# A transformer block on one Trainium2 core: where ScalarE copies the finished attention bank

## The chip, the core and the metric

The kernel runs on one core of a Trainium2 chip. A core has five engines that run their own instruction lists in order and meet at semaphores: TensorE (PE; PEld is its weight load), VectorE (DVE), ScalarE (ACT), GpSimd (POOL) and SyncE (SP, which issues most of the transfers). PE writes its products to PSUM, which attention uses as eight banks of 512 fp32 columns; DVE and ACT read PSUM and write SBUF. The metric is the device time of one execution in microseconds.

## The reference

The reference is one layer: a norm, one wide projection, three kinds of attention over 2048 tokens with heads of 64, an output projection, and a gated feed-forward part with a short convolution. Only attention is touched by the change. Cut to what the change works on, each head computes this for a block of 128 queries:

```
s = jnp.einsum('nbqgrd,nbkgd->ngrbqk', qb, kb, preferred_element_type=jnp.float32) * (hd ** -0.5)
s = jnp.where(mask, s + bias, -jnp.inf)
m = jnp.max(s, axis=-1)
p = jnp.exp(s - m[..., None])
den = jnp.sum(p, axis=-1)
o = jnp.einsum('ngrbqk,nbkgd->nbqgrd', p, vb.astype(jnp.float32))
o = o / den
```

Heads differ in which keys a query sees: compressed keys (kind k), folded neighbours (kind b, with strides 1, 4 and 16), a window of 128 (kind c), a window of 512 (kind w), and eight chosen blocks of 64 (kind s, computed over all earlier keys with the others masked).

## The kernel before, in words

`attend` treats attention as 36 units (one head of one kind each), in the order k b b six times, then six c, then w s six times. A unit has 16 tiles of 128 queries, so there are 576 tiles; four tiles in a row form a group, 144 groups g. All engines walk the same numbered steps n, one per tile (lines 1998, 2066 and 2225), each at its own pace, held together by semaphores alone.

What happens to a tile, by helper:

- `scores` (PE, lines 1928 and 1929): two products per piece of up to 512 keys into one of three PSUM banks `s_ps`.
- `bias` (DVE, line 2128): adds the table, takes the row maximum, writes the tile to SBUF (`w_small`, six buffers of up to 640 keys, or `w_big`, three wider ones). The maximum lands in `a_stats`.
- `weigh` (ACT, line 2043): the exponential in place, with the row sum; an ACTIVATE and, for most kinds, a small read of the accumulator.
- `turn` (PE, line 1940): transposes the 128x128 blocks into `a_t_ps`; `take` (ACT or DVE in turn, line 2032) copies each batch of up to four blocks to `a_turned_w`.
- `weigh_values` (PE, line 1973): once per group, at step 4g+6, sums values times turned weights of the four tiles in the single bank `ot_ps` and signals `summed`. Before it starts it waits until the bank's previous content has been taken (`ot_taken`).
- `take_out` (ACT, line 2051): copies `ot_ps` to `a_ot`, signals `ot_taken`; for kind c a small exponential of 4 columns follows (line 2057).
- `turn_out` (PE, line 1986): at step 4g+10 of PE, ahead of the value products of the next group, transposes `a_ot` into `a_on_ps`; DVE's `finish` scales and stores it.

Scores are made ahead of use. The planner (lines 1533 to 1541) gives each tile the step at which its scores are issued: five steps ahead for narrow tiles and two for wide ones, but not before the tile that had the same buffer has been turned; its exponential (`weigh_at`) stands one step behind. Where a group's blocks fill two batches, the scores of two tiles are issued at once, so the exponentials come in pairs, at steps 4g+7 and 4g+9, or 4g+8 and 4g+9, while the steps between have none.

ACT's body of a step is: exponentials of the step, then `take_out((n - 8) // 4)` in every step divisible by four, then the batches that close in the step.

Of the kernel before, what the change touches and what calls it, by code (L numbers as in the profile page):

```python
# [1473 lines left out]
def attend(nc, idt, z_parts, v_heads, gates, bias_b, bias_c, bias_s, bias_w, own_block, sinks, cmp_bias, pick_bias,  # L1474
# [86 lines left out]
    def value_steps(g):  # L1561

        unit = units[g // 4]
        mine = [(t, unit.tiles[t]) for t in range(4 * (g % 4), 4 * (g % 4) + 4)]
        every = [(kb, [t for t, kbs in mine if kb in kbs]) for kb in sorted({kb for _, kbs in mine for kb in kbs})]
        if unit.kind == "k":
            return [(kb, has, None) for kb, has in every]
        halves = []
        for half in range(2):
            some = [(kb, has, half) for kb, has in every if kb % 2 == half]  # L1570
            bare = [t for t, kbs in mine if all(kb % 2 != half for kb in kbs)]
            halves.append(some + [(None, [t], half) for t in bare])
        return [step for pair in zip_longest(*halves) for step in pair if step is not None]
# [11 lines left out]
    for g in range(N // 4):  # L1585
        sums.append(sums[-1] + len({half for _, _, half in value_steps(g)}))
# [10 lines left out]
    def through(u):  # L1597
        return piece0[(u + 1) * NT]

    with ExitStack() as ctx:  # L1600
# [81 lines left out]
        def weights(n):  # L1682
            width = len(units[n // NT].tiles[n % NT]) * P
            return (w_small if shared[n] else w_big)[:, slot[n], 0:width]

        def selection(g):

            return w_big[0:NS, 1 + g, :]

        def out_width(g):  # L1690
            return HD + 1 + NS if kind[g // 4] == "k" else 2 * HD
# [322 lines left out]
        def take(eng, e, some):  # L2014
            for b in some:
                batch = batches[b]
                if batch["eng"] != e:
                    continue
                g, count = batch["u"], len(batch["of"])
                eng.wait_ge(turned, b + 1)  # L2020
                if g is None:
                    g, q = batch["pick"]
                    out = selection(g)[:, q * 512:(q + 1) * 512].bitcast(F32R)
                    src = t_ps[0:NS, b % TB].rearrange("p i q -> p (i q)")
                    ins = eng.activation(out, src, ACT.Copy) if e == 0 else eng.tensor_copy(out, src)
                    ins.then_inc(taken[e], 1)
                    continue
                if g >= 2:
                    eng.wait_ge(summed, sums[g - 1])
                out = turned_w[:, g % 2, batch["place"]:batch["place"] + count, :]  # L2030
                src = t_ps[:, b % TB, 0:count, :]
                ins = eng.activation(out, src, ACT.Copy) if e == 0 else eng.tensor_copy(out, src)  # L2032
                ins.then_inc(taken[e], 1)

        @blk.scalar
        def _(act):
            def weigh(n):
                if len(units[n // NT].cuts(n % NT)) > 1:
                    act.wait_ge(peaked, tops[n])
                else:  # L2040
                    act.wait_ge(biased, piece0[n + 1])
                total = dens[:, n % 32:n % 32 + 1] if kind[n // NT] != "k" else None
                act.activation(weights(n), weights(n), ACT.Exp, bias=negm[:, n % 32:n % 32 + 1], scale=-1.0,  # L2043
                               accum_out=total).then_inc(weighed, 1)

            def take_out(g):
                act.wait_ge(summed, sums[g + 1])
                if g:
                    act.wait_ge(out_turned, g)
                w = out_width(g)  # L2050
                act.activation(ot[0:w, :], ot_ps[0:w, :], ACT.Copy).then_inc(ot_taken, 1)
                u = g // 4
                if kind[u] == "c":

                    act.wait_ge(out_done, g - 1)
                    at, h = (4 * g) % 32, units[u].h
                    act.activation(es[:, (4 * g) % 8:(4 * g) % 8 + 4], negm[:, at:at + 4], ACT.Exp,
                                   bias=sink[:, h:h + 1]).then_inc(es_done, 1)

            def mix_weights(t):  # L2060
                act.wait_ge(gap_done, t + 1)
                if t:
                    act.wait_ge(num_done, t)
                act.activation(mixw[:], gap[:], ACT.Exp, scale=-1.0).then_inc(mixw_done, 1)

            for n in range(N + 7):
                if n == 6:
                    act.wait_ge(gate_in, 16)
                    act.activation(gate[:], gate[:], ACT.Exp, scale=-1.0).then_inc(gexp_done, 1)
                if n - 1 in mix_steps:  # L2070
                    mix_weights(mix_steps.index(n - 1))
                if n == own_step:

                    act.wait_ge(own_in, 16)
                    act.wait_ge(scored, through(kind.index("w") - 1))
                    act.activation(k_lo[1][HD:HD + NS, :], w_big[HD:HD + NS, 0, :], ACT.Copy).then_inc(own_done, 1)
                if n < N:
                    for m in weigh_at[n]:
                        weigh(m)
                if n >= 8 and n % 4 == 0:  # L2080
                    take_out((n - 8) // 4)
                if n < N:
                    take(act, 0, closing[n])

        @blk.vector
        def _(dve):
# [1186 lines left out]
def layer(nc, x, g_mix_pre, g_mix_post, g_ffn_pre, g_ffn_post, w_z, w_v, pos_t, w1, b1_t, w2, sinks, w_out, w_ffn,  # L3273
# [15 lines left out]
    with ExitStack() as keep:  # L3289
# [30 lines left out]
        with ExitStack() as mid:  # L3320
            w_small = mid.enter_context(nc.sbuf_tensor("w_small", [P, SMALL, NARROW], F32))
            w_rows = [tile[:, a:a + D].bitcast(F32) for tile in (k0_hi, k0_lo) for a in (0, D)]
            first_o = low[:, 0, :].bitcast(F32).rearrange("p (k n) -> p k n", n=D)
            narrow = w_small[:].rearrange("p s n -> p (s n)")
            w_rows += [narrow[:, a * D:(a + 1) * D] for a in range(3)] + [near[:].rearrange("p s n -> p (s n)")[:, 0:D]]
            attend(nc, idt, z_parts, v_heads, gates, bias_b, bias_c, bias_s, bias_w, own_block, sinks, cmp_bias, pick,
                   kc_hi, kc_lo, vk, sel_t, parts, near_parts, o_heads, o_mid, low[:, 0:2, :],
                   (k0_hi[:], low[:, 2, :]), (k0_lo[:], low[:, 3, :]), near, w_small, qm, vs, wo_copy, wo_moved, w_rows, w_in, first_o, o_last, keys_in)
            mix_ffn(nc, idt, o_heads, o_mid, first_o, o_last, w_rows, w_in, x, g_mix_post, g_ffn_pre, g_ffn_post, x1, h2_rest, g_up,
                    w_ffn, conv_w, conv_b, kc_f[:].rearrange("p a g n -> p (a g n)"), vk[:].rearrange("p g n -> p (g n)"),  # L3330
                    near[:].rearrange("p s n -> p (s n)"), narrow, low[:], low_f[:],
                    [tile[:] for tile in (k0_hi, k0_lo, qm)], [tile[:] for tile in (k0_hi_f, k0_lo_f, qm_f)], values[:, 0:T], out)
# [58 lines left out]
```

## Time and profile before

| what | value |
|---|---|
| median of 3 runs | 3151.5 us (3148.58 to 3151.92) |
| profiled execution | 3153.93 us, of which the span of the trace is 3152.2 us |
| attention in the trace | about 720 to 1592 us |
| PE, DVE, ACT busy over the span | 97%, 65%, 47% |

The busy shares average over the projection, attention and feed-forward stages. Attention is the part where three engines hand each tile to one another several times, and its first part (kinds k, b and c, to about 1096 us) has short steps of about one microsecond, its second part (w and s) long ones.

### The profile page before, as it was taken

To read this page: it belongs to the slowest core of one execution; us is meant where nothing else is said; L and a number is where in the kernel's file an instruction comes from. 1 tells how busy PE (TensorE), PEld (TensorE's weight loads), DVE (VectorE), ACT (ScalarE), POOL (GpSimd) and SP (SyncE) were. 2 spreads that over 40 slices of the span, in tenths; PEclk is the share of its full clock that TensorE was granted. 3 is DMA by queue.
4 is the path that set the end of the run, shared out by engine and by line. 5 is a ranking of instruction groups with operands and counts; after the bars stand their busy time and mean duration, and the time that the engine had idled before them with its cause. 6 is when DMAs were issued, how large, how long until landed. Compare 5 with 4: busy or idle time off the path is not lost. (4 is left out here: it accounts for less than half of the span.)

```text
span 3152.2 us, 44863 instructions
## 1 busy us (share of the span) xinstructions
PE 3048.0 (97%) x16138; PEld 2482.5 (79%) x16138; DVE 2063.1 (65%) x3931; ACT 1468.7 (47%) x2657; POOL 1202.5 (38%) x840
## 2 busy tenths in 40 slices
PE   8999999999888999999999999999999999999998
PEld 8888888887767766766678778888888788888887
DVE  5565565556768977877744687777555477777343
ACT  5332443236767866666633444444434344444332
POOL 2444244310000024442110198888110688885010
PEclk9999999999999999999999999999999999999999
DMA  4464545376666623431144522221565222223553
GB/s 142 163 187 144 176 156 172 124 209 224 240 222 240 184 69 83 134 89 43 61 114 126 170 87 81 90 84 67 187 218 186 97 83 92 81 80 113 185 196 107
DMA packets 274811, 433.90 MB, mean 138 GB/s; under 512 B 125760, under 2 KB 178240, under 8 KB 261568
## 3 DMA queue, kind: packets, MB, share of 16 engines
q1 hardware_dynamic: 265600, 395.70, 38.1%
q0 software_dynamic: 8992, 35.33, 3.4%
q8 instruction: 131, 2.15, 0.3%
q14 instruction: 88, 0.72, 0.1%
HBM read 312.51 MB, written 126.84 MB: 139 GB/s over the span
## 5 line engine op out<-in xcount | busy, mean ns | idle before, releaser
L1111 PE MATMUL z_banks<-ops,z_area 128*128 128x512 f32 x1720 | 434.1, 391 | 3.2 <-DVE z_area L858 3.2
L3194 PE MATMUL f_banks<-f_wt 128*128 128x512 f32 x1776 | 406.1, 389 | 0.0
L3194 PEld LDWEIGHTS f_banks<-f_wt 128*128 128x128 f32 x1776 | 333.3, 188 | 69.2
L1111 PEld LDWEIGHTS z_banks<-ops,z_area 128*128 128x128 f32 x1720 | 322.9, 188 | 70.3 <-DVE z_area L858 3.6
L2564 POOL TENSOR_TENSOR f_wt<-f_wt_f,f_wt 128x1024 fp32r<-128x1024 f32 x132 | 316.1, 2418 | 64.6 <-ACT f_wt L2695 59.1
L2043 ACT ACTIVATE w_small<-w_small,a_stats 128x128 f32<-128x128 f32 (+3 forms) x510 | 256.2, 516 | 90.5 <-DVE a_stats L2128 63.2
L3165 PE MATMUL f_banks<-low,f_wt 128*128 128x512 f32 x704 | 274.0, 389 | 0.0
L2986 DVE SCALAR_TENSOR_TENSOR near<-w_small,vk,near 128x1024 f32<-128x1024 f32 x88 | 231.2, 2628 | 1.7
L2128 DVE CUSTOM_DVE_ANT_0 w_small<-a_s_ps,near 128x128 f32<-128x128 f32 (+2 forms) x456 | 164.5, 392 | 89.2 <-PE a_s_ps L1929 79.1
L1973 PE MATMUL a_ot_ps<-a_turned_w,vs 128*64 128x256 f32 (+3 forms) x1452 | 221.3, 428 | 0.0
L3165 PE MATMUL f_banks<-f_oo,f_wt 128*128 128x512 f32 x704 | 217.0, 390 | 2.5 <-ACT kc_f L2729 1.2
L1940 PE MATMUL a_t_ps<-idt,w_small 128*128 128x128 f32 x1092 | 212.8, 280 | 5.0 <-DVE a_turned_w L2032 2.6
L2032 ACT ACTIVATE a_turned_w<-a_t_ps 128x512 f32<-128x512 f32 (+3 forms) x255 | 137.1, 545 | 149.1 <-PE a_t_ps L1940 149.1
L2986 DVE SCALAR_TENSOR_TENSOR w_small<-w_small,vk 128x1024 f32<-128x1024 f32 x88 | 158.2, 1798 | 66.5 <-ACT w_small L2755 66.5
L2997 DVE TENSOR_TENSOR f_wt<-f_wt_f,f_wt 128x512 fp32r<-128x512 f32 x88 | 60.8, 691 | 205.1 <-ACT f_wt L2768 204.8
L3130 PE MATMUL f_banks<-f_wt,f_oo 128*128 128x512 f32 x768 | 179.3, 392 | 1.4 <-DVE f_wt L2527 1.4
L1973 PEld LDWEIGHTS a_ot_ps<-a_turned_w,vs 128*64 128x64 f32 x1452 | 106.2, 137 | 93.1 <-issue 75.8
L2760 ACT ACTIVATE near<-near 128x1024 f32<-128x1024 f32 x44 | 46.8, 1063 | 268.2 <-DVE near L2986 268.2
L2032 DVE COPY a_turned_w<-a_t_ps 128x512 f32<-128x512 f32 (+3 forms) x255 | 158.8, 624 | 17.9 <-PE a_t_ps L1940 16.0
L1111 PE MATMUL z_banks<-low,z_area 128*128 128x512 f32 x560 | 168.4, 390 | 1.5 <-DVE z_st_lo L923 1.5
L2765 ACT ACTIVATE f_wt<-f_wt_f 128x1024 fp32r<-128x1024 f32 x74 | 78.3, 1058 | 195.4 <-DMA f_wt_f<-in_w_ffn 195.3
L3130 PEld LDWEIGHTS f_banks<-f_wt,f_oo 128*128 128x128 f32 x768 | 142.8, 188 | 31.6 <-DVE f_wt L2527 2.7
(306 smaller groups left out, 7079.4 us busy)
## 6 DMA issues: line engine op xcount, KB each, us to landing
low<-z_parts SPq DMA_DIRECT2D x46, 1024.0 KB, 6.2
f_wt_f<-in_w_ffn SPq DMA_DIRECT2D x74, 512.0 KB, 4.1
z_area_f<-in_w_z SPq DMA_DIRECT2D x54, 512.0 KB, 5.1
f_raw_f<-in_w_ffn SPq DMA_DIRECT2D x22, 1024.0 KB, 4.8
f_wt_f<-in_w_ffn SPq DMA_DIRECT2D x22, 1024.0 KB, 5.3
g_up<-near SPq DMA_DIRECT2D x44, 512.0 KB, 2.6
f_wt_f<-g_up SPq DMA_DIRECT2D x88, 256.0 KB, 4.3
z_parts<-z_st_hi SPq DMA_DIRECT2D x68, 256.0 KB, 2.3
```

Of the source, the lines that this page charges most:

```text
L1111: last = pe.matmul(banks[:, bank, :], w[:, c * P:(c + 1) * P], rows[:, c * 512:(c + 1) * 512], start=(first and c == 0 and q == 0), stop=( ...
L1940: ins = pe.transpose(t_ps[:, b % TB, i, :], weights(n)[:, x * P:(x + 1) * P], idt[:])
L1973: ins = pe.matmul(ot_ps[lines, at:at + count * P], values, rows, start=(x == mine[0]), stop=(x == mine[-1]), skip_group_check=True)
L2032: ins = eng.activation(out, src, ACT.Copy) if e == 0 else eng.tensor_copy(out, src)
L2043: act.activation(weights(n), weights(n), ACT.Exp, bias=negm[:, n % 32:n % 32 + 1], scale=-1.0, accum_out=total).then_inc(weighed, 1)
L2128: dve.tensor_tensor_reduce(weights(n)[:, a:z], s_ps[:, c % SB, 0:z - a], table[:, at + a:at + z], -0.125, floor, ALU.add, ALU.min, low).th ...
L2564: pool.tensor_tensor(a_lo(n, first, count), src, a_hi(n, first, count).bitcast(F32), ALU.subtract)\
L2765: act.activation(hi, raw, ACT.Copy).then_inc(wdh_done, 1)
L2986: dve.scalar_tensor_tensor(out=acc[b], in0=u[:, b, i:HALF + i], scalar=cw[:, b, i, j:j + 1], in1=acc[b], op0=ALU.mult, op1=ALU.add).then_i ...
L3130: last = pe.matmul(mix[:, k, n * 512:(n + 1) * 512], oo[:, k, part, c, :], w_part(w, c)[:, n, :], start=(c == 0 and i == 0), stop=(c == DC ...
L3165: last = pe.matmul(banks[:, 4 * (n % 2) + bank, :], w[:, c * P:(c + 1) * P], rows[:, c * 512:(c + 1) * 512], start=(first and c == 0 and x ...
L3194: last = pe.matmul(banks[:, 2 * t + n, :], g[:, tok], w[:, n, :], start=(d == 0 and x == 0), stop=(d == NF - 1 and x == 2))
```

## The change

`take_out` of group g moves from step 4g+8, where it stood behind the step's exponentials and ahead of its batch copies, to the end of step 4g+7. So on ACT's list it passes the exponentials of step 4g+8, where that step has any. Nothing is added or removed.

```diff
                 if n < N:
                     for m in weigh_at[n]:
                         weigh(m)
-                if n >= 8 and n % 4 == 0:
-                    take_out((n - 8) // 4)
                 if n < N:
                     take(act, 0, closing[n])
+                if n >= 7 and n % 4 == 3:
+                    take_out((n - 7) // 4)
```

PE's, DVE's, POOL's and SP's lists are the same as before. On ACT 69 of the 144 copies change place: 22 pass two exponentials of narrow tiles (kinds k, b and c), 47 pass one exponential (at the step from c to w, and in w and s). The other 75 stand at steps without exponentials and keep their place among ACT's instructions.

Two places, on ACT. First a head of kind b with stride 4, before; `a_turned_w<-a_t_ps` is a batch copy, `w_small` rows are exponentials, `a_ot<-a_ot_ps` is the moved copy:

```order
L2032 ACTIVATE a_turned_w<-a_t_ps 128x512
L2043 ACTIVATE w_small,a_stats<-w_small,a_stats 128x256 x2
L2051 ACTIVATE a_ot<-a_ot_ps 128x512
L2043 ACTIVATE w_small,a_stats<-w_small,a_stats 128x128
L2043 ACTIVATE w_small,a_stats<-w_small,a_stats 128x256
```

And the same stretch of ACT's list now:

```order
L2032 ACTIVATE a_turned_w<-a_t_ps 128x512
L2051 ACTIVATE a_ot<-a_ot_ps 128x512
L2043 ACTIVATE w_small,a_stats<-w_small,a_stats 128x256 x2
L2043 ACTIVATE w_small,a_stats<-w_small,a_stats 128x128
L2043 ACTIVATE w_small,a_stats<-w_small,a_stats 128x256
```

The copy has passed two exponentials of 256 columns and stands right behind the batch copy.

Second, on ACT, the start of a head of kind s, before (`a_w_big` rows are exponentials of wide tiles, `a_mixw` is a small weight for another part):

```order
L2032 ACTIVATE a_turned_w<-a_t_ps 128x256
L2032 ACTIVATE a_turned_w<-a_t_ps 128x512
L2043 ACTIVATE a_w_big,a_stats<-a_w_big,a_stats 128x768
L2051 ACTIVATE a_ot<-a_ot_ps 128x512
L2032 ACTIVATE a_turned_w<-a_t_ps 128x128
L2064 ACTIVATE a_mixw<-a_gap 128x12
```

And now:

```order
L2032 ACTIVATE a_turned_w<-a_t_ps 128x256
L2032 ACTIVATE a_turned_w<-a_t_ps 128x512
L2051 ACTIVATE a_ot<-a_ot_ps 128x512
L2043 ACTIVATE a_w_big,a_stats<-a_w_big,a_stats 128x768
L2032 ACTIVATE a_turned_w<-a_t_ps 128x128
L2064 ACTIVATE a_mixw<-a_gap 128x12
```

The copy has passed one exponential of 768 columns; the batch copy behind the two keeps its place.

## Rows read from the trace of the kernel before

**Rows 1.** Page, part 1: busy us, share and instructions of each engine.
```profile
PE 3048.0 (97%) x16138; PEld 2482.5 (79%) x16138; DVE 2063.1 (65%) x3931; ACT 1468.7 (47%) x2657; POOL 1202.5 (38%) x840
```

**Rows 2.** Waits of PE, 740 to 1096 us: total us, times, longest us.
```profile
PE a_s_ps L1928 <- DVE a_stats L2128: 14.6, 25, 2.3
PE a_on_ps L1986 <- ACT a_ot L2051: 9.9, 21, 0.5
```

**Rows 3.** Timeline of PE, kind b: start us, duration us, [idle before <- releaser].
```profile
898.92 0.38 PE L1973 MATMUL a_ot_ps<-a_turned_w,a_blank 128*64 128x128 f32 x2
...
899.80 0.28 PE L1929 MATMUL a_s_ps<-low 128*128 128x256 f32 x1
899.92 0.27 PE L1940 MATMUL a_t_ps<-idt,w_small 128*128 128x128 f32 x1
...
900.71 0.73 PE L1940 MATMUL a_t_ps<-idt,w_small 128*128 128x128 f32 x5
901.98 0.66 PE L1986 MATMUL a_on_ps<-idt,a_ot 128*128 128x128 f32 x4 [0.53 <-ACT a_ot L2051]
```

**Rows 4.** Timeline of ACT, the same stretch.
```profile
898.35 0.57 ACT L2032 ACTIVATE a_turned_w<-a_t_ps 128x512 f32<-128x512 f32 x1
900.35 0.51 ACT L2043 ACTIVATE w_small<-w_small,a_stats 128x256 f32<-128x256 f32 x1 [1.42 <-DVE a_stats L2128]
...
901.36 0.57 ACT L2051 ACTIVATE a_ot<-a_ot_ps 128x512 f32<-128x512 f32 x1
901.83 0.39 ACT L2043 ACTIVATE w_small<-w_small,a_stats 128x128 f32<-128x128 f32 x1
```

**Rows 5.** Timeline of PE and ACT at a copy that ACT waited for.
```profile
914.10 1.02 PE L1973 MATMUL a_ot_ps<-a_turned_w,vk 128*97 128x512 f32 x2
...
915.16 0.60 ACT L2051 ACTIVATE a_ot<-a_ot_ps 97x512 f32<-97x512 f32 x1 [0.85 <-PE a_ot_ps L1973]
```

**Rows 6.** Timeline of DVE, the stretch of rows 3.
```profile
899.88 0.42 DVE L2128 CUSTOM_DVE_ANT_0 w_small<-a_s_ps,near 128x256 f32<-128x256 f32 x1 [0.67 <-PE a_s_ps L1929]
...
900.58 0.56 DVE L2032 COPY a_turned_w<-a_t_ps 128x384 f32<-128x384 f32 x1
```

**Rows 7.** Timeline of ACT and DVE in a head of kind c.
```profile
1030.88 0.51 ACT L2043 ACTIVATE w_small<-w_small,a_stats 128x256 f32<-128x256 f32 x1 [0.64 <-DVE a_stats L2128]
...
1032.36 0.28 ACT L2057 ACTIVATE a_es<-a_stats,a_sink 128x4 f32<-128x4 f32 x1
1032.55 0.50 ACT L2043 ACTIVATE w_small<-w_small,a_stats 128x256 f32<-128x256 f32 x1
...
1033.56 0.48 DVE L2128 CUSTOM_DVE_ANT_0 w_small<-a_s_ps,near,a_nsink 128x256 f32<-128x256 f32 x1 [0.62 <-PE a_s_ps L1929]
```

**Rows 8.** Windows, five heads of kind c: length, busy PE, PEld, DVE, ACT.
```profile
1003.10:1076.90 73.80, 71.69 (x595) 58.72 (x595) 69.09 (x261) 63.89 (x220) 3.33 (x4) 1.00 0.57 191
```

**Rows 9.** Waits of PE and PEld, 1096 to 1580 us (kinds w, s).
```profile
PE a_t_ps L1940 <- ACT a_turned_w L2032: 8.3, 13, 1.7
...
PE a_on_ps L1986 <- ACT a_ot L2051: 0.3, 1, 0.3
...
PEld a_on_ps L1986 <- ACT a_ot L2051: 2.6, 7, 0.6
```

**Rows 10.** Timelines of ACT and PE in heads of kind s.
```profile
1230.25 1.79 ACT L2043 ACTIVATE a_w_big<-a_w_big,a_stats 128x1792 f32<-128x1792 f32 x1 [0.86 <-DVE a_stats L2132]
...
1233.15 0.33 PE L1940 MATMUL a_t_ps<-idt,a_w_big 128*128 128x128 f32 x1 [0.39 <-ACT a_turned_w L2032]
...
1241.73 0.55 PE L1940 MATMUL a_t_ps<-idt,a_w_big 128*128 128x128 f32 x3 [1.73 <-ACT a_turned_w L2032]
```

**Rows 11.** Timelines of ACT and PE at the start of two such heads.
```profile
1122.61 0.94 ACT L2043 ACTIVATE a_w_big<-a_w_big,a_stats 128x768 f32<-128x768 f32 x1
...
1123.69 0.55 PE L1940 MATMUL a_t_ps<-idt,a_w_big 128*128 128x128 f32 x3
...
1205.45 0.94 ACT L2043 ACTIVATE a_w_big<-a_w_big,a_stats 128x768 f32<-128x768 f32 x1 [3.48 <-DVE a_stats L2132]
```

**Rows 12.** Windows: length, busy PE, PEld, DVE, ACT, POOL, then PE's granted clock.
```profile
973.40:977.00 3.60, 3.60 (x27) 3.33 (x28) 2.44 (x12) 2.69 (x13) 0.50 (x1) 0.63 0.38 87
```

## Prediction

> **What bounds the kernel now.** I read the page first: PE is busy 97% of the span, and the share is no less in attention than elsewhere, so only time in which PE stands still can be won [rows 1]. Next the waits of PE in the first part of attention (kinds k, b, c). Two lines carry nearly all of it: PE waits 14.6 us in 25 places for DVE's biased scores, and 9.9 us in 21 places for `a_ot`, the copy that is moved [rows 2]. I then looked at where the 21 stand: each is at one of the 22 copies that pass two exponentials, none at a copy that keeps its place.
>
> Last I read one of them on three engines. PE's value products for the group end at 898.92 + 0.38 = 899.30 [rows 3]. ACT has been free since 898.35 + 0.57 = 898.92, and does nothing until 900.35, because the next thing on its list is an exponential whose scores are not biased yet (idle 1.42, released by DVE) [rows 4]. It runs two exponentials, and only at 901.36 the copy whose source has been ready for two microseconds. PE has finished the turns of its step at 900.71 + 0.73 = 901.44 and idles 0.53 for the copy [rows 3]. So the wait is one of order on ACT, not of ACT's speed.
>
> **What one stall is worth.** Matmuls overlap: one that waits for nothing starts 0.16 before the shown end of the one ahead (899.92 against 899.80 + 0.28) [rows 3]. Without the wait the turn of the output would start at 901.44 - 0.16 = 901.28, not at 901.98: 0.70 each, that is the shown idle plus 0.16.
>
> **The moved copy, narrow tiles.** In its new place the copy waits for `summed` with the exponentials behind it in ACT's list. How soon it follows is shown where ACT already waits there: PE's products end at 914.10 + 1.02 = 915.12, the copy starts at 915.16 [rows 5]. Put at 899.30 + 0.04 = 899.34, it lets the next instruction start 0.47 later (901.36 to 901.83 [rows 4]), at 899.81, and the exponential cannot start before 900.35 anyway. The cover is the 1.42 that ACT waits for DVE; if the cover were gone each copy would hold up its exponentials by 0.47. The cover has a reason: the exponentials of that step belong to scores that PE issues behind the value products (the DVE row at 899.88, which waits for them) [rows 6], so their input cannot be ready before the copy's.
>
> What is late next: the value products behind the turned output would begin at about 901.28 + 0.66 - 0.16 = 901.78 [rows 3] and need DVE's batch copy, done at 900.58 + 0.56 = 901.14 [rows 6]. So nothing else is late by then. DVE and ACT follow PE's scores and shift with them.
>
> Sum over the 21: 9.9 + 21 x 0.16 = 13.3 us [rows 2].
>
> **Kind c.** Five of the 21 lie here, and the cover is thinner: ACT waits 0.64 for DVE, and the copy brings its small exponential with it, 0.47 + (1032.55 - 1032.36 = 0.19) = 0.66 [rows 7]. The exponentials slip by some hundredths. The larger doubt is DVE: it is busy 69.09 of 73.80 us over five heads, 13.82 of 14.76 each, leaving 0.94 idle, of which 0.62 is the wait right behind the stall that goes [rows 7, 8]. Taking 0.6 out of a head leaves DVE 13.82 of 14.16 busy. The five are worth 5 x 13.3 / 21 = 3.2; they may give anything from nothing to that. I take four fifths, as the DVE idle that goes with the stall is as long as the stall: 0.6 us off, 12.7 left.
>
> **Wide tiles, gains.** In kinds w and s, and at the step into them, 47 copies pass one exponential. PE waits for `a_ot` little: 0.3 once in the matmul rows, 2.6 in seven places in the weight loads [rows 9]. Between 0.3 + 0.16 = 0.5 and 2.6 I take 1.0, nearer the matmul row, since weight loads run ahead. The copy also stands ahead of a batch copy that PE waits for. Where ACT idles ahead of the exponential (0.86 at 1230.25), the copy now fits into that idle and the batch copy comes 0.47 earlier, which would remove the 0.39 at 1233.15 [rows 10]. PE waits for ACT's batch copies 8.3 us in 13 places [rows 9]; three are of the kind at 1241.73 (1.7 each, far from any copy) [rows 10], the other ten stand right behind one. They add up to 8.3 - 3 x 1.7 = 3.2, with overlap 3.2 + 10 x 0.16 = 4.8. Bounds: 0 and 4.8; I take half, 2.4, because DVE's batches alternate with ACT's and can be late next.
>
> **Wide tiles, costs.** Here exponentials are only one step ahead, so a copy put before one can hold up PE. At 1123.69 PE turns the tile whose exponential ends at 1122.61 + 0.94 = 1123.55 and ACT had no idle ahead of it: that turn comes 0.47 later [rows 11]. There are six such places, one per head of kind s; in every second one ACT idles 3.48 ahead of the exponential and the copy costs nothing [rows 11]. Three at 0.47 are 1.4. Bounds: 0 and, were all 47 exposed, 47 x 0.47 = 22.1. I take 1.4.
>
> A rule that speaks against the change is that a wait on ACT holds up all behind it. The Trainium skill says it in "TensorE: Matmul & The Clock Gate", section "Architectural detail: the array is 16× 32×32, not 1× 128×128": ScalarE's queue is strict first-in first-out. The trace agrees: the copy of rows 4 was ready and stood behind a waiting exponential for two microseconds. For the length of the copy "ScalarE: Activation LUTs", section "What ACT_TABLE_LOAD costs", gives 186 ns + 0.833 ns per column less about 93 ns of overlap, an estimate of 0.52 for 512 columns against 0.47 measured; by it the three exposed places would cost 1.6 and all 47 24.4.
>
> **Sum.** 12.7 + 1.0 + 2.4 - 1.4 = 14.7 us won. The profiled execution took 3153.9, so 3139.2 in its terms; it lies 2.4 above the median of the runs, so 3136.8 in theirs: I predict 3137. PE's later stages wait for attention alone, so the gain should arrive at the end whole.
>
> **Rivals.**
>
> A, the wait moves into the exponentials. If in the narrow part the copy starts later than I think, the exponentials behind it slip and PE waits for weights to turn in place of the output. For: PE turns the first of the two tiles right behind its exponential (end 900.86, turns from 900.71 on) [rows 3, 4]. Against: the copy would have to start after 900.35 - 0.47 = 899.88, over half a microsecond behind its source [rows 3 to 5]. Half of 12.7 and none of the wide part: 3151.5 - 6.4 = 3145.1. Chance 0.16.
>
> B, slower. ACT's list in w and s becomes the limit: every copy ahead of an exponential delays it by 0.47, and PE, one step behind, waits each time: 3151.5 - 12.7 + 22.1 = 3160.9. It decides from the point at which 27 of the 47 delay PE (27 x 0.47 = 12.7). Against: ACT idles ahead of many of these exponentials, as at 1230.25 and 1205.45 [rows 10, 11]. Chance 0.04.
>
> C, no change. PE meets a next wait of the same length at each place, from DVE, for which it already waits in 25 places [rows 2]: 3151.5. Against: DVE itself idles for PE at the stall (0.67, 0.62) [rows 6, 7]. Chance 0.06.
>
> D, all of it: 13.3 + 2.6 + 4.8 = 20.7 and no cost, 3130.8. Chance 0.04.
>
> **How the numbers follow.** My forecast holds 0.70, with a band of its own from 3133 to 3141: the kind c term, the wide terms, and PE's clock. That clock fell to its lower level, 1.2 GHz, for part of one stretch (a mean of 0.63) after PE had waited 2.3 us for DVE [rows 2, 12]; shifted times may bring one such stretch more or less, (1 - 0.63) x 3.60 = 1.3 us each. The range holds the forecast and A and leaves out B, C and D: 3132 to 3147. A change under 0.2%, 6.3 us, could not be told from none, so faster begins below 3145.2: the forecast, D and a little over half of A, 0.83. Same: C and the rest of A, 0.13. Slower: B, 0.04.
>
> **What would show it.** In the profile after, the line PE `a_on_ps` <- ACT `a_ot` should fall from 9.9 to under 1 us before the start of w, the copies should show idle time released by `a_ot_ps` in these places, and the exponentials behind them should keep theirs, shortened. PE's wait for `w_small` growing by several us would be A; PE waiting for `a_w_big` in w and s for over 10 us would be B. That the `a_ot` wait is gone and attention is no shorter would be C.

## The result, and the profile after

The changed kernel takes 3130.89 us in the median of six runs (3128.01 to 3135.27); the kernel before takes 3150.34 on the same chip (six runs, 3147.96 to 3151.92). The ratio is 0.9939, with an interval of 0.9928 to 0.9949: 19.5 us faster, where 14.5 were forecast. The time, forecast at 3137, lies 1.1 us below the low end of the range, which is less than the scatter: the interval of the ratio reaches up to 3134.3. Of the 6.1 us between forecast and time 1.2 is the median of the kernel before, 3151.5 in the three runs that the forecast started from and 3150.3 in six. The direction and the place of the gain were right; the rest is that the sum came out too small.

The profiled execution of the kernel after took 3128.01 us with a span of 3126.2, that is 26 us less than the profiled one of before. Not all of that is the change: the lists outside attention are the same, yet the two executions differ there by 6.4 us. What the change does is read from the time between the first and the last turn of an output tile on PE (`turn_out`, line 1986). The groups of this line, of the kernel before and then of the kernel after (durations in ns as min/median/max, then the first and the last start in us):

```profile
L1986 PE MATMUL a_on_ps<-idt,a_ot x576: 244/273/441, 735.3 to 1589.2; 128*128 128x128 f32 x156, 97*128 97x97 f32 x36
```

```profile
L1986 PE MATMUL a_on_ps<-idt,a_ot x576: 243/273/369, 732.6 to 1566.9; 128*128 128x128 f32 x156, 97*128 97x97 f32 x36
```

That is 853.9 us before and 834.3 after: 19.6 less, which is the 19.5 of the medians. A second profiled execution of the changed kernel gave 834.3 again. I call this time the stretch below. Because the 576 turns stand in the same order in every kernel here, their starts can also be set side by side group by group, and the difference of two kernels grows in steps that show which group won or lost what. The two executions of the changed kernel agree in these steps to 0.03 us from the second group on. Where TensorE's clock falls in one of two executions, the step shows that too (last section).

The page, part 1, of the kernel after, answers to [rows 1]:

```profile
PE 3034.3 (97%) x16138; PEld 2477.9 (79%) x16138; DVE 2061.7 (66%) x3931; ACT 1473.2 (47%) x2657; POOL 1204.1 (39%) x840
```

PE's share is 97% as before; a gain of 0.6% does not show in a share. It shows in the waits of PE in the narrow part, 740 to 1096 us, which answer to [rows 2] (total us, times, longest us):

```profile
PE a_s_ps L1928 <- DVE a_stats L2128: 14.6, 25, 2.3
PE a_t_ps L1995 <- DVE a_turned_w L2205: 5.8, 6, 1.0
...
PE a_t_ps L1940 <- ACT w_small L2043: 0.6, 3, 0.2
PE a_t_ps L1940 <- ACT a_turned_w L2032: 0.3, 1, 0.3
```

The line for `a_ot`, 9.9 us in 21 places, is gone, and the largest wait, for DVE's biased scores, is the same 14.6 in 25 places. Rival A would have shown in the line for `w_small`; it holds 0.6 us, and 0.7 before.

One stall, read again on three engines at the group of [rows 3, 4, 6]. ACT after (start us, duration us, idle before and its releaser):

```profile
887.30 0.57 ACT L2032 ACTIVATE a_turned_w<-a_t_ps 128x512 f32<-128x512 f32 x1
888.02 0.60 ACT L2051 ACTIVATE a_ot<-a_ot_ps 128x512 f32<-128x512 f32 x1
888.99 0.51 ACT L2043 ACTIVATE w_small<-w_small,a_stats 128x256 f32<-128x256 f32 x1 [0.37 <-DVE a_stats L2128]
```

The copy stands ahead of the exponential and starts 0.09 after its source (887.55 + 0.38 = 887.93 below). The exponential still waits 0.37 for DVE where it waited 1.42, so it is not delayed. PE after, the same stretch:

```profile
887.55 0.38 PE L1973 MATMUL a_ot_ps<-a_turned_w,a_blank 128*64 128x128 f32 x2
...
889.35 0.73 PE L1940 MATMUL a_t_ps<-idt,w_small 128*128 128x128 f32 x5
889.91 0.60 PE L1986 MATMUL a_on_ps<-idt,a_ot 128*128 128x128 f32 x4
890.45 1.08 PE L1973 MATMUL a_ot_ps<-a_turned_w,vs 128*64 128x256 f32 x8
```

The turn of the output now starts 0.17 before the shown end of the turns ahead of it (889.35 + 0.73 = 890.08), and it lasts 0.60 where it lasted 0.66 behind the wait [rows 3]. DVE after:

```profile
888.52 0.42 DVE L2128 CUSTOM_DVE_ANT_0 w_small<-a_s_ps,near 128x256 f32<-128x256 f32 x1 [0.67 <-PE a_s_ps L1929]
...
890.55 0.17 DVE L2149 COPY a_oh<-a_stats 128x8 f32<-128x8 f32 x1 [0.23 <-PE a_on_ps L1986]
```

DVE still idles 0.67 for PE's scores, as in [rows 6], and 0.23 for the turned output. So DVE is not late anywhere here: this rules out rival C for kind b.

Kind c, which answers to [rows 7]. ACT after:

```profile
1014.71 0.58 ACT L2051 ACTIVATE a_ot<-a_ot_ps 128x512 f32<-128x512 f32 x1
1015.18 0.29 ACT L2057 ACTIVATE a_es<-a_stats,a_sink 128x4 f32<-128x4 f32 x1
1015.44 0.51 ACT L2043 ACTIVATE w_small<-w_small,a_stats 128x256 f32<-128x256 f32 x1
```

ACT no longer idles ahead of this exponential, where it waited 0.64 [rows 7]: the copy and its small exponential fill that time, as foreseen.

The five heads between the turns of groups 71 and 91, which answer to [rows 8] (length, then busy PE, PEld, DVE, ACT):

```profile
988.40:1058.90 70.50, 70.50 (x597) 58.72 (x596) 68.92 (x259) 64.44 (x221) 3.33 (x4) 1.00 0.61 202
```

The five heads take 70.50 us where they took 73.80: 3.30 less, 0.66 a head. PE is busy 70.50 of 70.50, without one wait, and DVE 68.92 of it, 98%. The idle time of PE that went is 73.80 - 71.69 = 2.11; the other 1.19 is PE's busy time, 0.24 a head, though it does the same work. Shown busy time thus holds time that a wait cost.

In the wide part the waits of PE, 1080 to 1560 us, answer to [rows 9]:

```profile
PE a_t_ps L1940 <- DVE a_turned_w L2032: 5.4, 14, 0.7
PE a_t_ps L1940 <- ACT a_turned_w L2032: 5.2, 4, 1.7
PE a_s_ps L1928 <- DVE a_peak L2128: 2.4, 6, 0.5
PE a_t_ps L1940 <- ACT a_w_big L2043: 1.5, 6, 0.3
PE a_on_ps L1986 <- ACT a_ot L2051: 0.7, 1, 0.7
```

PE's wait for ACT's batch copies fell from 8.3 us in 13 places to 5.2 in four, of which three are the 1.6 to 1.7 us that lie far from any copy; with one just ahead of this window (1079.36, below) it is 5.5 in five. The wait for `a_w_big` is 1.5 in six places (0.6 in two before): far from the 10 us that were to show rival B. The 0.7 for `a_ot` is group 142, one of those whose copy kept its place.

Group by group the stretch lost 14.8 us up to group 94 at steps next to moved copies, 0.6 where the clock fell in the execution of before and not in this one, and 4.2 from group 95 on: 19.6.

### The profile page after: what moved, and what is told of

It reads as the page before. It is cut to its first block and busy times, and to the rows that moved or that the text cites. A ratio compares the mean times of both kernels' runs of the same rounds, so it can differ in the third digit from the quotient of the medians.

```text
span 3126.2 us, 44863 instructions
## 1 busy us (share of the span) xinstructions
PE 3034.3 (97%) x16138; PEld 2477.9 (79%) x16138; DVE 2061.7 (66%) x3931; ACT 1473.2 (47%) x2657; POOL 1204.1 (39%) x840
```

## Experiments

Each experiment edits the same few lines of ACT's loop (2077 to 2083). Two moves to be told apart are the narrow copies (groups 0 to 94, which pass two exponentials) and the wide ones (95 to 143, which pass one). The edits are shown against the changed kernel unless said otherwise, without a rewriting of the loop over the exponentials that does the same as before.

**The narrow copies alone**

```diff
-                if n < N:
-                    take(act, 0, closing[n])
-                if n >= 7 and n % 4 == 3:
+                if n >= 8 and n % 4 == 0 and not ((n - 8) // 4 < 95):
+                    take_out((n - 8) // 4)
+                take(act, 0, closing[n] if n < N else [])
+                if n >= 7 and n % 4 == 3 and ((n - 7) // 4 < 95):
                     take_out((n - 7) // 4)
```

> The copy moves for groups 0 to 94 only (kinds k, b, c: the 22 copies that pass two narrow exponentials); from group 95 on it stays at its old place. Theory 1 (order on ACT; each stall is worth its shown idle plus 0.16 of overlap plus 0.06 because the output turn itself is shorter when PE does not wait, 0.66 to 0.60): 22 stalls give 14.9 us, and PE's output turns, first to last start, span 853.9 - 14.9 = 839 us (0.6 less if no clock fall lies in it). Theory 2 (the forecast's sizes were right, 12.7 here, and the rest of the measured 19.5 is TensorE's clock at its lower level less often): the stretch shrinks by 12.7. Theory 3 (the wide part carries the surplus): 12.7 here and about 7 in the other half.

Measured: 3134.79 us against 3150.08, ratio 0.9947 (0.9934 to 0.9959), that is 15.3 less; the stretch is 838.6, also 15.3 less. The waits of PE, 740 to 1084 us:

```profile
PE a_s_ps L1928 <- DVE a_stats L2128: 14.6, 25, 2.3
...
PE a_on_ps L1986 <- ACT a_ot L2051: 0.3, 1, 0.3
```

The 0.3 is group 95, the first of the wide copies. Every step of a narrow group is the same as in the changed kernel to 0.01 us; here too 0.6 of the 15.3 is the fall of the clock that the execution of before had. So the stalls of PE for `a_ot` gave 14.7 of the 19.0 us that the moved copies won, over three quarters, against the 12.7 of theories 2 and 3.

**The wide copies alone** (the same edit with the two conditions exchanged)

> The copy moves for groups 95 to 143 only (47 copies that pass one exponential); before that it stays. Theory 1: 4.3 to 4.8 us won, from batch copies that come 0.47 earlier and nine small stalls, and the three exposed exponentials cost about 0.1 each, not 0.47. Theory 2: 2.0 us. The rival that ACT's strict order makes this half slower: 0 or a loss.

Measured: 3146.45 against 3150.08, ratio 0.9987 (0.9978 to 0.9996), 3.6 less; the stretch is 850.0, 3.9 less. The clock fell in this execution at 0.4 more cost than in that of before; the wide groups by themselves won 4.2, step for step those of the changed kernel but for some hundredths. With the narrow part that makes 15.3 + 3.6 = 18.9 of the 19.5 of the whole, so the two halves add up and do not depend on each other. The waits of PE, 1095 to 1580 us:

```profile
PE a_t_ps L1940 <- ACT a_turned_w L2032: 5.5, 5, 1.7
...
PE a_t_ps L1940 <- ACT a_w_big L2043: 1.5, 6, 0.3
```

The fall of the wait for ACT's batches and the small rise for `a_w_big` are there without any narrow move.

**The narrow copy between the two exponentials** (against the kernel before)

```diff
-                    for m in weigh_at[n]:
-                        weigh(m)
+                for i, m in enumerate(weigh_at[n] if n < N else []):
+                    weigh(m)
+                    if i == 0 and n % 4 == 0 and 8 <= n < 388:
+                        take_out((n - 8) // 4)
-                if n >= 8 and n % 4 == 0:
+                if n >= 8 and n % 4 == 0 and not (n < 388 and weigh_at[n]):
                     take_out((n - 8) // 4)
```

> In the 22 narrow places the copy stands between the two exponentials instead of ahead of both; the wide half keeps the old place. The copy then comes about 0.5 us earlier than before. Theory 1: each stall loses 0.5 of its 0.65 to 0.75, 22 x 0.5 = 11 us won, and PE still shows a little idle for a_ot, most in kind b with stride 4. A rival, that only a copy ahead of all exponentials helps because the exponentials behind it are late in turn: under 5 us.

Measured: 3139.29 against 3150.08, ratio 0.9965 (0.9952 to 0.9979), 10.8 less; the stretch is 10.4 less, of which 0.2 is a fall of the clock at less cost. The steps are 0.49 at 19 of the 22 moved groups, about the time of the one exponential that the copy passed (891.43 to 891.94), where the whole move gives 0.65 to 0.76. ACT and PE of this kernel:

```profile
891.43 0.51 ACT L2043 ACTIVATE w_small<-w_small,a_stats 128x256 f32<-128x256 f32 x1 [0.93 <-DVE a_stats L2128]
...
891.94 0.58 ACT L2051 ACTIVATE a_ot<-a_ot_ps 128x512 f32<-128x512 f32 x1
```

```profile
891.79 0.73 PE L1940 MATMUL a_t_ps<-idt,w_small 128*128 128x128 f32 x5
892.57 0.66 PE L1986 MATMUL a_on_ps<-idt,a_ot 128*128 128x128 f32 x4
```

The turn starts as soon as the copy ends (891.94 + 0.58 = 892.52), and PE shows only 0.05 of idle (891.79 + 0.73 = 892.52 to 892.57). Yet the whole move wins another 0.26 here. A wait that the trace shows as nearly nothing costs the overlap as well: 0.05 + 0.16 + 0.06 = 0.27.

**Kind c alone** (the same edit for groups 72 to 94)

> The copy moves in kind c alone (groups 72 to 94, five of them change place). Theory 1 (DVE's idle in a head goes with PE's stall): 0.65 per head, 3.2 us, and no PE wait is left in that stretch. Rival (DVE, 94% busy there, is the bound): at most 1 us, with PE waiting for DVE's scores instead.

Measured: 3145.51 us in one run; the stretch is 851.1, 2.8 less. The five steps are 0.59 and 0.06 each, 3.2 together; 0.4 went the other way at group 64, where the clock fell in both executions, in this one at more cost. The waits of PE, 1000 to 1076 us, hold one line:

```profile
PE a_on_ps L1986 <- ACT a_ot L2051: 0.4, 1, 0.4
```

That is the copy of group 71, which lies outside. The theory that DVE would hold a head of kind c back falls.

**The narrow copies one step earlier still**

```diff
-                if n >= 7 and n % 4 == 3:
-                    take_out((n - 7) // 4)
+                if n >= 6 and n % 4 == 2 and (n - 6) // 4 < 95:
+                    take_out((n - 6) // 4)
+                if n >= 7 and n % 4 == 3 and (n - 7) // 4 >= 95:
+                    take_out((n - 7) // 4)
```

> In the narrow part every copy (groups 0 to 94) moves one step further ahead, to the end of step 4g+6, so it also passes the exponentials of step 4g+7; the wide part is as in the changed kernel. Theory 1 (the move is free only while its source is ready before the inputs of what stands behind it): the exponentials of step 4g+7 have their scores before the value products end, so they now queue behind a waiting copy; PE waits for w_small where it did not, 0.3 to 0.8 us in the groups of kinds b and c with two blocks per tile, and the kernel is 5 to 20 us slower than the changed one. Rival (earlier is always as good or better): within 2 us of the changed kernel.

Measured: 3132.66 against 3151.01, ratio 0.9939 (0.9926 to 0.9953). Against 3131.62, the changed kernel on the same chip, that is 1 us more, which the scatter of the runs does not tell from none; the stretch is 837.0, 2.7 more, of which 1.7 is a fall of the clock. I had expected 5 to 20; the time is what the rival forecast, but not for its reason, since earlier is not as good everywhere. A head of kind c loses 0.35 to 0.5, four heads of kind b (stride 1) lose 0.2 to 0.3 at one group each and two more 0.3 and 0.4 (groups 32 and 68), and the groups without exponentials in their step win back 0.07 to 0.23 each. ACT of this kernel in kind c:

```profile
1029.92 0.60 ACT L2051 ACTIVATE a_ot<-a_ot_ps 128x512 f32<-128x512 f32 x1 [0.36 <-PE a_ot_ps L1973]
1030.42 0.29 ACT L2057 ACTIVATE a_es<-a_stats,a_sink 128x4 f32<-128x4 f32 x1
1030.61 0.50 ACT L2043 ACTIVATE w_small<-w_small,a_stats 128x256 f32<-128x256 f32 x1
```

Its waits of PE, 985 to 1068 us:

```profile
PE a_t_ps L1940 <- ACT w_small L2043: 1.2, 5, 0.2
```

Here ACT waits 0.36 for the bank with ready exponentials behind it, and PE waits for these, 1.2 us in five places. This is the mechanism of rival A, made on purpose, and the cost of a copy put too early. The Trainium skill says in "TensorE: Matmul & The Clock Gate", section "Architectural detail: the array is 16× 32×32, not 1× 128×128", that ScalarE's queue is strictly first-in first-out; these rows agree, and so does the exponential that stands behind the waiting copy.

**The six exposed places back**

```diff
-                if n < N:
-                    take(act, 0, closing[n])
-                if n >= 7 and n % 4 == 3:
+                if n >= 8 and n % 4 == 0 and not ((n - 8) // 4 not in range(99, 144, 8)):
+                    take_out((n - 8) // 4)
+                take(act, 0, closing[n] if n < N else [])
+                if n >= 7 and n % 4 == 3 and ((n - 7) // 4 not in range(99, 144, 8)):
                     take_out((n - 7) // 4)
```

> As the changed kernel, but the six copies ahead of the first wide exponential of a kind s head (groups 99, 107, ... 139) are back at the old place. Forecast's price: 3 x 0.47 = 1.4 us won back. Theory 1 after the result: three give back 0.11 to 0.14 each and three lose 0.06 each, so about 0.2 us; PE's waits for a_w_big fall from 1.5 to about 0.6 us and its waits for DVE's batch copies rise by as much.

Measured: 3131.44 us in one run; the stretch is 834.0, 0.3 less. Group 99 wins 0.17 and the one behind it gives back 0.07, group 131 wins 0.20, group 115 nothing, and the three with idle ahead nothing. PE's wait for `a_w_big` falls back from 1.5 us to 0.6. The price of the exposed exponentials was about 0.3, not 1.4.

**What the experiments pointed to.** Groups 99, 115 and 131 at the old place and group 142, which waits 0.7, one step earlier:

```diff
+                if n >= 8 and n % 4 == 0 and (n - 8) // 4 in (99, 115, 131):
+                    take_out((n - 8) // 4)
...
-                if n >= 7 and n % 4 == 3:
-                    take_out((n - 7) // 4)
+                if n == 574 or n >= 7 and n % 4 == 3 and (n - 7) // 4 not in (99, 115, 131, 142):
+                    take_out(n // 4 - 1)
```

> As the changed kernel, with the three copies that cost (groups 99, 115, 131) at the old place and group 142's copy a step earlier, where ACT has no exponentials left and its source is ready 2 us before. Theory 1: 0.3 us from the three and 0.7 + 0.2 from the stall at group 142, 1.2 us less than the changed kernel between first and last output turn; too little for the timing to tell.

Measured: 3130.93 against 3151.01, ratio 0.9933 (0.992 to 0.9945). The steps came: 99 wins 0.17, 131 0.20, and 142 0.87, of which 143 gives back 0.38. A fall of the clock took 0.6 of it again in the profiled execution; its stretch is 834.2. In time it can't be told from the changed kernel, which ran beside it:

> The changed kernel once more, on the chip of the runs beside it. Theory 1: the stretch between the first and the last output turn is 834 us again, and each of the 22 stalled groups is shorter by the same 0.59 to 0.81 us; what differs between executions lies outside, in the places where TensorE's clock is at its lower level.

Measured: 3131.62 (3129.73 to 3134.37), ratio 0.9938 (0.9924 to 0.9951), stretch 834.3.

Last, the same with 16 groups of kinds k and b taken one step earlier, those that won when all narrow copies went there (against the edit just shown):

```diff
-                if n == 574 or n >= 7 and n % 4 == 3 and (n - 7) // 4 not in (99, 115, 131, 142):
-                    take_out(n // 4 - 1)
+                early = (11, 13, 23, 25, 35, 37, 47, 49, 51, 53, 55, 57, 59, 61, 63, 69, 142)
+                if n > 6 and (n % 4 == 2 and n // 4 - 1 in early or n % 4 == 3 and n // 4 - 1 not in early + (99, 115, 131)): take_out(n // 4 - 1)
```

> The copy's place chosen per group: end of step 4g+6 for 16 groups of kinds k and b whose next batch ACT copies itself (there the copy a step earlier gained 0.07 to 0.22 us each in e5_early), the old place for groups 99, 115 and 131, step 4g+6 for group 142, and the changed kernel's place for all others. If those steps carry over one by one: 2.5 us from the 16 and 0.8 from the other four, 831 us between first and last output turn and 3.3 us under the changed kernel. Rival (the gains of e5_early were PE catching up on what it lost elsewhere, so they go when nothing is lost): 0.8 us alone.

Measured: 3129.1 (3125.38 to 3132.75) against 3151.26, ratio 0.9924 (0.9911 to 0.9938). All 16 groups gave their 0.07 to 0.23, 2.6 us together, but the clock fell twice in the profiled execution and took 3.2 back, so its stretch is 833.9. It is the lowest median of all, and its interval overlaps that of the changed kernel; whether it beats it stays open.

## Why the prediction was right and where it was wrong

**The cause was right.** ACT had a copy whose source was ready and kept it behind exponentials that waited for DVE. The line of 9.9 us is gone, nothing took its place, and moving the narrow copies alone gives 15.3 of 19.5.

**Four terms of the sum were mis-sized.** They made 14.7; the steps at the moved copies make 19.0. The price of a stall was 1.5 too small, kind c had 0.6 taken off for nothing, the wide costs were 1.4 where 0.25 was measured, and the wide gains 3.4 where 4.45 was measured.

**What one stall is worth was mis-sized.** The step "0.70 each, that is the shown idle plus 0.16" left out 0.06: the turn behind a wait lasts 0.66 and in flow 0.60, and the next products follow sooner by that. Measured, the nine stalls with 0.53 of idle gave 0.76 each, the twelve with 0.42 to 0.43 gave 0.65. For 21 that is 1.3 more. The 22nd copy, of group 28, gave another 0.21, though the matmul rows show no wait there. PE before:

```profile
836.77 0.27 PE L1940 MATMUL a_t_ps<-idt,w_small 128*128 128x128 f32 x1
837.04 0.66 PE L1986 MATMUL a_on_ps<-idt,a_ot 128*128 128x128 f32 x4
```

The turn starts at the very end of the one ahead (836.77 + 0.27), with no idle time, but without the overlap of 0.16 and with the length of 0.66: 0.22 by the corrected price.

The weight loads do show it, and they show the right price of the others as well, which the prediction did not read: of these rows it used only those of the wide part [rows 9]. PEld before, at group 28 and at the stall of [rows 3]:

```profile
837.04 0.20 PEld L1986 LDWEIGHTS a_on_ps<-idt,a_ot 128*128 128x128 f32 x2 [0.22 <-ACT a_ot L2051]
...
901.98 0.42 PEld L1986 LDWEIGHTS a_on_ps<-idt,a_ot 128*128 128x128 f32 x4 [0.77 <-ACT a_ot L2051]
```

The waits of PEld for `a_ot` in the narrow part, before (740 to 1096 us) and after (740 to 1081 us):

```profile
PEld a_on_ps L1986 <- ACT a_ot L2051: 15.8, 27, 0.8
```

```profile
PEld a_on_ps L1986 <- ACT a_ot L2051: 0.8, 5, 0.2
```

That is 15.0 us less in 22 places fewer, the 22 copies, where 14.8 was won; one by one 0.77 shown gave 0.76, and 0.22 gave 0.21. The matmul rows of the same wait held 9.9.

The Trainium skill states in "Perfetto Trace Analysis", section "Tensor Engine Instruction (MATMUL, LD_WEIGHTS)", that the end of a TensorE instruction is computed by the profiler and not observed. No run here can show that by itself; what the rows show is that PE's busy time in five heads of kind c fell by 1.19 us with the same work in it, so the idle time of the matmul rows alone is too small a price for a wait.

**Kind c was mis-sized.** "I take four fifths" took 0.6 off. All five came whole, 3.2. DVE is busy 68.92 of 70.50, so it is close to being the limit, but it is not the limit yet: PE is busy the whole time. Together the narrow part is 12.7 + 1.3 + 0.2 + 0.6 = 14.8, as measured.

**The wide costs were mis-sized.** "Three at 0.47 are 1.4" took each delay of an exponential for a delay of all that follows. ACT after at the place of [rows 11], group 99:

```profile
1103.66 0.59 ACT L2051 ACTIVATE a_ot<-a_ot_ps 128x512 f32<-128x512 f32 x1
1104.14 0.94 ACT L2043 ACTIVATE a_w_big<-a_w_big,a_stats 128x768 f32<-128x768 f32 x1
```

Four places of PE after in the wide part, of which the two in the middle belong here:

```profile
1079.36 0.55 PE L1940 MATMUL a_t_ps<-idt,w_small 128*128 128x128 f32 x3 [0.32 <-ACT a_turned_w L2032]
...
1105.22 0.55 PE L1940 MATMUL a_t_ps<-idt,a_w_big 128*128 128x128 f32 x3 [0.24 <-ACT a_w_big L2043]
...
1106.07 0.49 PE L1940 MATMUL a_t_ps<-idt,a_w_big 128*128 128x128 f32 x3
...
1214.55 0.41 PE L1940 MATMUL a_t_ps<-idt,a_w_big 128*128 128x128 f32 x2 [0.25 <-DVE a_turned_w L2032]
```

The copy now starts right behind a batch copy, the exponential behind it, and PE's turn at 1105.22 waits 0.24 for that, as foreseen. But before, the turn behind it waited as well, in the weight loads, for DVE's batch copy. Two rows of the weight loads before:

```profile
1117.68 0.42 PEld L1986 LDWEIGHTS a_on_ps<-idt,a_ot 128*128 128x128 f32 x4 [0.33 <-ACT a_ot L2051]
...
1124.80 0.20 PEld L1940 LDWEIGHTS a_t_ps<-idt,a_w_big 128*128 128x128 f32 x2 [0.36 <-DVE a_turned_w L2032]
```

After, the turn at 1106.07 waits for nothing. The new wait stands in place of an old one, and the step lost is 0.11 here, nothing at group 115 and 0.14 at 131, 0.25 together. Putting the copies back gave 0.3.

**The wide gains were mis-sized, by term.** Taken were 1.0 + 2.4 = 3.4; measured are 4.2 + 0.25 = 4.45.

- The wait for `a_ot` in the weight loads, as at 1117.68, was real time: its six places at groups 98, 106, 114, 122, 130 and 138 show 0.33 to 0.35 each and gave 0.25 to 0.28 each, 1.6. "Nearer the matmul row" was the wrong side. The one wait that the matmul rows showed, 0.3 at group 95, gave nothing: the step there won 0.47 and the next group gave 0.48 back, and PE now waits 0.32 at 1079.36 for ACT's batch copy. ACT's batch copy stands behind the moved copy and the exponential in either order, so it did not come earlier.
- Of the batch copies nine of "the other ten" went from the list, and the tenth, at group 141, fell from 0.63 to 0.17. But only four paid: the three at groups 97, 113 and 129 showed 0.30 each and gave 0.49 each, 1.5, and group 141 gave 0.35. The other six gave 0.05 or less each. So this term was worth 1.8, not 2.4. PE before, at groups 97 and 141, and then after, at group 141:

```profile
1111.31 0.55 PE L1940 MATMUL a_t_ps<-idt,w_small 128*128 128x128 f32 x3 [0.30 <-ACT a_turned_w L2032]
...
1565.09 0.33 PE L1940 MATMUL a_t_ps<-idt,a_w_big 128*128 128x128 f32 x1 [0.63 <-ACT a_turned_w L2032]
```

```profile
1546.45 0.33 PE L1940 MATMUL a_t_ps<-idt,a_w_big 128*128 128x128 f32 x1 [0.17 <-ACT a_turned_w L2032]
```

- At the place that the prediction named, 1233.15 [rows 10], nothing was won: the row at 1214.55 is what stands there now, 0.25 for DVE's batch. This is the reason that I gave for halving, and it holds there.
- A gain that no term had are the steps of 0.25 and 0.26 at groups 112 and 128, each the first of a head of kind w: a wait of PE for DVE's `a_peak`, 0.33 and 0.32 before, is gone there. What took it away was not traced. At group 112 it also went, with a step of 0.22, in the kernel with the copy between the exponentials, where no wide copy moved, so that one may not be due to the move. The last half microsecond of the 4.45 lies in steps of 0.07 and less.

**The sum.** 14.8 + 4.2 = 19.0, and 0.6 for the fall of the clock that this profiled execution lacked. Rival D named nearly this time (20.7 won), but by other terms: its narrow part was too small and its wide part too large. Rivals A, B and C are out by the waits shown above. The range's low end assumed that the doubtful terms would stay discounted; all but that of the batch copies went the other way together.

## What to carry to other kernels

On an engine that works its list in order, put a copy at the point where its source is ready, ahead of work that still waits for something else; one place earlier it begins to wait itself and holds up what is ready. Price a wait of PE at the idle time of its matmul row plus the lost overlap, here 0.22 us on top of 0 to 0.53 shown, and read the weight-load row of the same wait beside it: in the narrow part here it held the whole price (15.0 shown, 14.8 won), in the wide part somewhat more than it (2.0 shown in the six places above, 1.6 won). Take off for "the next limit" only what a row shows of it. Before charging a delay, look whether the delayed instruction's follower waits for something else at that place already.

## What the runs showed of the hardware beyond that

The granted clock of TensorE fell, or did not fall, behind the same wait. In the profiled execution of the changed kernel PE waits 2.29 us for DVE, and the clock stays at its upper level, 2.4 GHz (timeline of PE, then windows: length, busy PE, PEld, DVE, ACT, POOL, granted clock):

```profile
959.68 0.33 PE L1928 MATMUL a_s_ps<-k_hi,low 128*128 128x128 f32 x1 [2.29 <-DVE a_stats L2128]
```

```profile
960.60:964.20 3.60, 3.06 (x34) 2.53 (x32) 3.23 (x20) 2.73 (x11) 0.50 (x1) 1.00 0.47 114
```

In the kernel with three groups put back and one taken earlier, whose list differs nowhere near, the same instruction comes after the same wait, and the clock is at its lower level, 1.2 GHz, for most of what follows (0.58 in the mean):

```profile
961.48 0.33 PE L1928 MATMUL a_s_ps<-k_hi,low 128*128 128x128 f32 x1 [2.29 <-DVE a_stats L2128]
```

```profile
962.00:966.00 4.00, 4.00 (x31) 3.46 (x28) 2.95 (x15) 2.36 (x11) 0.50 (x1) 0.58 0.36 90
```

It also fell there in the profiled executions of before [rows 12], of the wide copies alone, of the copy between the exponentials, of kind c alone, of the one a step earlier and of the last kernel, and did not in the second one of the changed kernel, in that of the narrow copies alone or in that of the six put back. One fall cost 0.4 to 1.7 us of the stretch; that of the kernel before cost 0.6, where the prediction had priced one at 1.3. What decides it was not found; it is one part of the scatter of some 3 us about each median, and a gain of 1 or 2 us can hide behind it.
